# First parts stored contiguously, quarters of later loads between them, no warm-up matmuls, and feed-forward splits two to four chunks in advance, in a hybrid encoder block on 8 cores

## The chip, the cores and the metric

One Trainium2 chip; the program runs on all 8 cores, each on its own block of 256 tokens, with no exchange between them. Cores 0 to 3 are one die and 4 to 7 the other. The metric is the device time of the slowest core in microseconds (us), lower is better.

## The reference, cut to what matters

```python
h = _rmsnorm(x, norm1_w[layer])
proj = h @ w_in[layer]                      # 1024 -> 768 (attention) + 2048 (recurrence)
ya = _swa_sink_attention(qa, ka, va, ...)   # banded, 2 chunks of 64
yb = _hgrn2(qb, fb, ib, gb, ...)            # gated linear recurrence over 2048 tokens
x = x + (jnp.concatenate([ya, yb], axis=-1) @ w_out[layer])
h = _rmsnorm(x, norm2_w[layer])
gate, up = jnp.split(h @ w_gate_up[layer], 2, axis=-1)
x = x + ((jax.nn.silu(gate) * up) @ w_down[layer])
```

All of it is float32. The state of the recurrence at a block's start needs the columns F (gates) and I (values) of every earlier token, so each core computes these two projections for all blocks before its own; the other columns it needs for its own block alone (and K and V for one block before).

## The kernel before, in words

**Products.** TensorE multiplies float32 as three products of halves: each weight and each input is split into a rounded part "hi" (type fp32r) and the rest "lo", and hi*hi, lo*hi and hi*lo are added in PSUM. ScalarE makes the hi of a weight chunk (line 669; in parts, line 681), VectorE subtracts to get lo (line 1183; in parts, line 1197), and TensorE waits for the lo. A chunk is 128 partitions x 2048 floats, 1 MB; the weights are cut into 48 of them on the host, and ten slots in SBUF hold them in turn.

**Order.** A plan written out by hand, `make_plan`, is a list of steps; each engine walks the whole list and emits what is its own of every step, in that order. Its waits are semaphores. All loads are issued by SyncE in the plan's order.

**The start.** SyncE loads the constants (`consts`: identity matrix, norm weights, rotary tables and more, 1388 bytes a partition), then the core's own input block x0 (8 slices of 128 features, in five transfers) interleaved with the parts of the first four chunks F0, F1, I0 and I1: a chunk is loaded in four parts, each 2048 bytes of a partition's 8192. Then `causal` (a mask), the chunk KV, the input block before (x1), QA0, QA1 and Q0, whole. TensorE runs seven matmuls on constants that are already there (`WARM_UP`, line 951), then projection F: for each of the 8 slices k it waits for the lo of weight part k and of input slice k (steps `xw`, "proj F", "proj2 F"). Then I0 (four parts), then step `ss`: a product of the sums of squares, which VectorE has reduced from x*x in one instruction of step `acc` (line 1204, tile `sq_sums`) that stands between its splits of I0 and of I1. Then I1, with `rsT` (the reciprocal roots turned and spread, tile `rs_bc`) in its middle, then KV. The first product of KV reuses the PSUM banks of F, so it waits until VectorE has scaled F out of them (step `fev`, line 1226, tile `f_o`), which stands behind VectorE's split of KV.

**The rest** until about 300 us are seven more rounds of F and I for the earlier blocks, with attention and the own block's recurrence between; then the output projection (`wo`), the second norm (`xa`, `xb`, `xd`, `h2`, `hl`) and the feed-forward: 22 products "gu" (gate and up of 128 channels, one chunk each), and 22 products "dn" (two to a chunk). After each "gu" ScalarE copies the small half out of PSUM (`small_part`, line 855), VectorE adds it (`gu_sum`, line 1445), ScalarE takes SiLU (line 858), VectorE multiplies (line 1449), and both split the result. The PSUM banks of "gu" alternate in two pairs: product n waits for the `gu_sum` of product n-2. The splits of feed-forward chunks stand `SPLIT_AHEAD` = 4 chunks before the product that uses them:

```python
while done < min(len(FFN_CHUNKS), used + SPLIT_AHEAD):
```

x1 is loaded by line 590, whole chunks by line 564, parts by line 567, slices of x0 by line 578, the constants by line 569.

Of the kernel before, what the change touches and what calls it, by code (L numbers as in the profile page):

```python
# [31 lines left out]
ROUNDS = SEQ // TB  # L32
KT = D // P
# [25 lines left out]
WARM_UP = 7  # L59
# [263 lines left out]
def build_in(nc, ctx, dram, out):  # L323
# [212 lines left out]
    def _(sp):  # L536
# [29 lines left out]
        def load_part(name, k):  # L566
            sp.dma_start(w_raw[SLOT[name]][:, PART[k]], dram["w"][CHUNKS.index(name), :, PART[k]]).then_inc(first_w_loaded[name][k], 16)  # L567

        sp.dma_start(consts[:], dram["consts"]).then_inc(consts_in, 16)
        for step in PLAN:  # L570
            kind = step[0]
            if kind == "load":
                load(step[1])
            elif kind == "xload":
                r, s = step[1], step[1] % 2
                if r == 0:
                    for part, (k0, k1) in enumerate(FIRST_X):
                        sp.dma_start(x_raw[s][:, k0:k1, :], dram["xT"][r, :, k0:k1, :]).then_inc(first_x_loaded[part], 16)
                        for k in range(k0, k1):
                            load_part(FIRST[k // KH], k % KH)  # L580
                    for name in FIRST[2:]:
                        for k in range(KH):
                            load_part(name, k)
                    sp.dma_start(causal[:], dram["causal"]).then_inc(causal_in, 16)
                else:
# [4 lines left out]
                    sp.dma_start(x_raw[s][:], dram["xT"][r]).then_inc(x_loaded[s], 16)  # L590
# [277 lines left out]
    def _(pe):  # L868
# [82 lines left out]
        for _ in range(WARM_UP):  # L951
            pe.matmul(st_bank[:], block_starts[:, 0:P], block_starts[:], start=True, stop=True)
# [604 lines left out]
```

## Time and profile before

| | us |
|---|---|
| median of 3 runs | 517.41 |
| lowest, highest | 515.76, 533.44 |
| the profiled execution, own time | 516.14 |
| its span, slowest core (core 7) | 514.0 |
| its spans over all cores | 510.1 to 514.0 |

Times in the trace count from the start of the span. The span is that of one core, from its first to its last instruction; the execution's own time is 2.1 us longer. The rows are read in the prediction. "PE" is TensorE, "DVE" VectorE, "ACT" ScalarE, "POOL" GpSimd, "SP" SyncE; "x<-DVE w_lo L1183" behind an idle time names who ended it.

### The profile page before, as it was taken

What the parts mean: (1) busy time and instruction counts of PE and PEld (TensorE: products, weight loads), DVE (VectorE), ACT (ScalarE), POOL (GpSimd) and SP (SyncE); (2) the same over time, 40 slices, a digit from 0 to 9 for tenths busy, and PEclk for the clock granted to TensorE, in tenths of its full rate; (3) what the DMA queues carried; (4) which work ended last, traced back from release to release, by engine and by line L of the source; (5) the groups of instructions that cost most, each with busy time, mean ns of one, the idle gap of its engine ahead of it and who ended that gap; (6) DMA issues with size and microseconds to landing.
All of it is one profiled execution on the core that took longest, in us unless ns stands there. A gap on an engine that the chain in (4) does not pass through costs nothing.

```text
span 514.0 us, 7592 instructions; the slowest of 8 cores (510.1 to 514.0 us)
## 1 busy us (share of the span) xinstructions
PE 491.6 (96%) x3018; PEld 435.5 (85%) x3018; DVE 316.2 (62%) x478; ACT 271.3 (53%) x447; POOL 21.1 (4%) x34
## 2 busy tenths in 40 slices
PE   3799999999999999989999999989999999999997
PEld 1788899988898998979898888878888888888885
DVE  1586753689668287954856647666764666566513
ACT  2468553557765273666667643755555364535511
POOL 2200000000000004000000010000000000000000
PEclk8799999999999999998999999999999999999999
DMA  6994435020200202020003584643366336644002
GB/s 94 252 338 154 164 124 205 2 82 1 83 2 0 83 2 82 2 82 1 1 2 142 212 268 157 246 151 110 149 247 226 147 128 236 246 156 159 13 1 82
DMA packets 11554, 62.07 MB, mean 121 GB/s; under 512 B 1280, under 2 KB 1792, under 8 KB 4864
## 3 DMA queue, kind: packets, MB, share of 16 engines
q1 hardware_dynamic: 11520, 61.59, 35.1%
q8 instruction: 24, 0.39, 0.3%
q14 instruction: 10, 0.08, 0.0%
HBM read 60.54 MB, written 1.05 MB: 120 GB/s over the span
## 4 chain that ended last, share of the span: by engine, by line
PE 52%; issue 34%; ACT 3%; DVE 3%; DMA 2%; POOLq 2%; DVEq 2%; SPq 1%; POOL 0%; ACTq 0%
PE misc L947 11%; PE pj L878 8%; PE pj L879 8%; PE pj L880 8%; PE misc L948 6%; PE st_bank L947 4%; DMA x_raw<-xT 2%; PE st_bank L948 2%; POOLq L618 2%; DVE w_lo L1183 2%; DVEq L1227 1%; SPq L567 1%; DVEq L1252 1%; PE st_bank L992 1%; PE misc L1131 1%
## 5 line engine op out<-in xcount | busy, mean ns | idle before, releaser
L1183 DVE TENSOR_TENSOR w_lo<-w_raw,w_hi 128x2048 fp32r<-128x2048 f32 x44 | 99.6, 2289 | 44.0 <-ACT w_hi L669 44.0
L878 PE MATMUL pj<-x_hi,w_hi 128*128 128x256 f32 x320 | 94.6, 296 | 9.0 <-DVE w_lo L1197 8.7
L947 PE MATMUL misc<-h_lo_hi,w_hi 128*128 128x512 f32 (+1 forms) x272 | 95.3, 395 | 0.2 <-DVE w_lo L1183 0.2
L879 PE MATMUL pj<-x_lo,w_hi 128*128 128x256 f32 x320 | 92.4, 289 | 0.0
L880 PE MATMUL pj<-x_hi,w_lo 128*128 128x256 f32 x320 | 92.2, 288 | 0.0
L669 ACT ACTIVATE w_hi<-w_raw 128x2048 fp32r<-128x2048 f32 x44 | 82.4, 1904 | 8.0 <-DMA w_raw<-w 7.8
L948 PE MATMUL misc<-h_lo_hi,w_lo 128*128 128x256 f32 (+1 forms) x272 | 75.4, 277 | 0.0
L878 PEld LDWEIGHTS pj<-x_hi,w_hi 128*128 128x128 f32 x320 | 63.4, 198 | 11.6 <-DVE w_lo L1197 10.6
L878 PE MATMUL pj<-w_hi,x_hi 128*128 128x512 f32 (+1 forms) x168 | 64.3, 382 | 0.2 <-DVE f_o L1226 0.2
L879 PEld LDWEIGHTS pj<-x_lo,w_hi 128*128 128x128 f32 x320 | 63.5, 198 | 0.0
L880 PEld LDWEIGHTS pj<-x_hi,w_lo 128*128 128x128 f32 x320 | 63.3, 198 | 0.0
L880 PE MATMUL pj<-w_hi,x_lo 128*128 128x512 f32 (+1 forms) x168 | 63.0, 375 | 0.0
L879 PE MATMUL pj<-w_lo,x_hi 128*128 128x512 f32 (+1 forms) x168 | 62.8, 374 | 0.0
L947 PEld LDWEIGHTS misc<-h_lo_hi,w_hi 128*128 128x128 f32 x272 | 51.1, 188 | 12.2 <-DVE w_lo L1183 0.4
L948 PEld LDWEIGHTS misc<-h_lo_hi,w_lo 128*128 128x128 f32 x272 | 51.4, 189 | 0.4
L880 PEld LDWEIGHTS pj<-w_hi,x_lo 128*128 128x128 f32 x168 | 31.6, 188 | 5.9
L878 PEld LDWEIGHTS pj<-w_hi,x_hi 128*128 128x128 f32 x168 | 31.7, 188 | 5.7 <-issue 0.6
L879 PEld LDWEIGHTS pj<-w_lo,x_hi 128*128 128x128 f32 x168 | 31.7, 189 | 5.2
L947 PE MATMUL st_bank<-h_lo_hi,w_hi 128*128 128x512 f32 (+1 forms) x96 | 32.5, 388 | 2.1 <-DVE gu_sum L1445 1.4
L878 PE MATMUL pj<-w_hi,a_hi 128*128 128x512 f32 x88 | 34.5, 392 | 0.0
L879 PE MATMUL pj<-w_lo,a_hi 128*128 128x512 f32 x88 | 34.5, 392 | 0.0
L880 PE MATMUL pj<-w_hi,a_lo 128*128 128x512 f32 x88 | 34.2, 389 | 0.0
(197 smaller groups left out, 735.7 us busy)
## 6 DMA issues: line engine op xcount, KB each, us to landing
w_raw<-w SPq DMA_DIRECT2D x44, 1024.0 KB, 6.2
x_raw<-xT SPq DMA_DIRECT2D x7, 1024.0 KB, 4.9
w_raw<-w SPq DMA_DIRECT2D x16, 256.0 KB, 12.4
x_mid<-x_own SPq DMA_DIRECT2D x1, 1024.0 KB, 4.9
y<-x_mid SPq DMA_DIRECT2D x4, 256.0 KB, 2.1
x_raw<-xT SPq DMA_DIRECT2D x3, 256.0 KB, 11.0
n2w<-n2w SPq DMA_DIRECT2D x1, 512.0 KB, 6.0
x_raw<-xT SPq DMA_DIRECT2D x2, 128.0 KB, 7.6
```

The lines of the kernel that those rows point to most:

```text
L567: sp.dma_start(w_raw[SLOT[name]][:, PART[k]], dram["w"][CHUNKS.index(name), :, PART[k]]).then_inc(first_w_loaded[name][k], 16)
L618: pool.drain()
L669: act.activation(w_hi[s][:], w_raw[s][:], ACT.Copy).then_inc(w_hi_ready, 1)
L878: pe.matmul(to, still[0], moving[0], start=start, stop=False, skip_group_check=True)
L879: pe.matmul(to, still[0], moving[1], start=False, stop=False, skip_group_check=True)
L880: return pe.matmul(to, still[1], moving[0], start=False, stop=stop, skip_group_check=True)
L947: pe.matmul(halves[:, :, rows], still_hi, h2_both[:, :, k, rows], start=start, stop=False, skip_group_check=True)
L948: return pe.matmul(halves[:, 0, rows], still_lo, h2_hi[:, k, rows], start=False, stop=stop, skip_group_check=True)
L992: last = pe.matmul(st_bank[:, h * P:(h + 1) * P], wn[h // 2][:, h % 2, t, :], i_nat[:, t, h * P:(h + 1) * P], start=(r == 1 and h == 0 and ...
L1131: last = pe.matmul(to[:, kk * P:(kk + 1) * P], xn[:, t, k * P:(k + 1) * P], rs_diag[:, t, :], start=True, stop=True)
L1183: dve.tensor_tensor(w_lo[s][:], w_raw[s][:], w_hi[s][:].bitcast(F32), ALU.subtract).then_inc(w_ready, 1)
L1227: dve.drain()
```

## The change

- **Storage.** The parts of F0, F1, I0 and I1 and the slices of x0 get tensors of their own in device memory (`w_first`, `x_first`), in which each part lies in one piece: 256 KB in rows of 2048 bytes one behind another, where before the rows stood 8192 bytes apart. The partition side of the transfers, and the sizes of their rows, stay as they were.
- **Load order.** Only the 8 norm weights a partition of `consts` (32 bytes) are loaded first, with a semaphore of their own (`n1w_in`). KV is loaded in quarters, one behind each part of F1, and x1 in quarters, one behind each part of I0; then comes the rest of `consts`, then I1. VectorE's `acc` and ScalarE's `rsT` now wait for the rest of `consts` (`consts_in`).
- **Warm-up.** The seven matmuls are gone.
- **Feed-forward.** The second chunk (GU1) is split ahead of the second half of the norm instead of behind it, and the advance is 2 chunks at first, 3 from the fourth chunk used on and 4 from the eighth.

```diff
-CONST_WIDTH = {"ident": P, "n1w": KT, "gnw": 1, ...
+CONST_WIDTH = {"n1w": KT, "ident": P, "gnw": 1, ...
...
-    add(("wo", 3, 1, 1), ("xa", 1, 1), ("xb", 1), ("gu_early",), ("xd", 1), ("h2", 1, 0), ("h2", 1, 1), ("hl", 1, 0), ("hl", 1, 1))
-    split(FFN_CHUNKS[1])
+    add(("wo", 3, 1, 1), ("xa", 1, 1), ("wh", FFN_CHUNKS[1]), ("xb", 1), ("gu_early",), ("xd", 1), ("wl", FFN_CHUNKS[1]), ("h2", 1, 0), ("h2", 1, 1), ("hl", 1, 0), ("hl", 1, 1))
...
-            while done < min(len(FFN_CHUNKS), used + SPLIT_AHEAD):
+            while done < min(len(FFN_CHUNKS), used + min(SPLIT_AHEAD, 2 + used // 4)):
...
-            sp.dma_start(w_raw[SLOT[name]][:, PART[k]], dram["w"][CHUNKS.index(name), :, PART[k]]).then_inc(first_w_loaded[name][k], 16)
+            sp.dma_start(w_raw[SLOT[name]][:, PART[k]], dram["w_first"][FIRST.index(name), k]).then_inc(first_w_loaded[name][k], 16)
...
-        sp.dma_start(consts[:], dram["consts"]).then_inc(consts_in, 16)
+        sp.dma_start(consts[:, 0:KT], dram["consts"][:, 0:KT]).then_inc(n1w_in, 16)
...
-                        sp.dma_start(x_raw[s][:, k0:k1, :], dram["xT"][r, :, k0:k1, :]).then_inc(first_x_loaded[part], 16)
+                        sp.dma_start(x_raw[s][:, k0:k1, :], dram["x_first"][k0:k1].rearrange("k p t -> p k t")).then_inc(first_x_loaded[part], 16)
                         for k in range(k0, k1):
                             load_part(FIRST[k // KH], k % KH)
-                    for name in FIRST[2:]:
-                        for k in range(KH):
-                            load_part(name, k)
+                            if k >= KH:
+                                load_kv_quarter(k - KH)
+                    for k in range(KH):
+                        load_part("I0", k)
+                        load_x1_quarter(k)
+                    sp.dma_start(consts[:, KT:], dram["consts"][:, KT:]).then_inc(consts_in, 16)
+                    for k in range(KH):
+                        load_part("I1", k)
...
-        for _ in range(WARM_UP):
-            pe.matmul(st_bank[:], block_starts[:, 0:P], block_starts[:], start=True, stop=True)
...
             elif kind == "acc":
 
                 r = step[1]
+                if r == 0:
+                    dve.wait_ge(consts_in, 16)
```

SyncE's queue before, from the third transfer of x0 slices on (`w_raw1` is F1, `w_raw2` I0, `w_raw3` I1, `w_raw8` KV, `w_raw4` QA0, `x_raw0` x0, `x_raw1` x1; 128x512 is a part or quarter, 128x2048 a whole chunk):

```order
8 L578 DMA x_raw0_106<-xT 128x512
9 L567 DMA w_raw1_82<-w 128x512 x2
10 L578 DMA x_raw0_106<-xT 128x512
11 L567 DMA w_raw1_82<-w 128x512 x2
12 L567 DMA w_raw2_85<-w 128x512 x4
13 L567 DMA w_raw3_88<-w 128x512 x4
14 L584 DMA causal_49<-causal 128x128
15 L564 DMA w_raw8_103<-w 128x2048
16 L590 DMA x_raw1_107<-xT 128x2048
17 L564 DMA w_raw4_91<-w 128x2048
```

And now, from the third part of I0 on:

```order
22 L566 DMA w_raw2_85<-w_first 128x512
23 L574 DMA x_raw1_107<-xT 128x512
24 L566 DMA w_raw2_85<-w_first 128x512
25 L574 DMA x_raw1_107<-xT 128x512
26 L594 DMA consts_50<-consts 128x339
27 L566 DMA w_raw3_88<-w_first 128x512 x4
28 L597 DMA causal_49<-causal 128x128
29 L563 DMA w_raw4_91<-w 128x2048
```

The whole of x1 and, ahead of it, the whole of KV moved in front of the last parts of I0 and of all of I1; the rest of the constants, which was first, stands behind them.

VectorE's queue before, around the second half of the norm and the first "gu" (`w_lo3` is the split of GU1, `w_lo7` of GU2, `w_lo4` of DN0, `w_lo5` of GU3):

```order
276 L1434 TENSOR_SCALAR rs_diag_172<-consts_50,mid_rs_74 128x128
277 L1440 TENSOR_TENSOR h2_lo_hi_166<-misc2,h2_lo_hi_166 128x4x128
278 L1440 TENSOR_TENSOR h2_lo_hi_166<-misc0,h2_lo_hi_166 128x4x128
279 L1183 TENSOR_TENSOR w_lo3_89<-w_raw3_88,w_hi3_90 128x2048
280 L1183 TENSOR_TENSOR w_lo7_101<-w_raw7_100,w_hi7_102 128x2048
281 L1183 TENSOR_TENSOR w_lo4_92<-w_raw4_91,w_hi4_93 128x2048
282 L1183 TENSOR_TENSOR w_lo5_95<-w_raw5_94,w_hi5_96 128x2048
283 L1445 TENSOR_TENSOR gu_sum0_170<-small_part0_168,st_bank 128x256
284 L1445 TENSOR_TENSOR gu_sum0_170<-small_part0_168,misc1 128x256
```

And now:

```order
276 L1449 TENSOR_SCALAR rs_diag_172<-consts_50,mid_rs_74 128x128
277 L1196 TENSOR_TENSOR w_lo3_89<-w_raw3_88,w_hi3_90 128x2048
278 L1455 TENSOR_TENSOR h2_lo_hi_166<-misc2,h2_lo_hi_166 128x4x128
279 L1455 TENSOR_TENSOR h2_lo_hi_166<-misc0,h2_lo_hi_166 128x4x128
280 L1196 TENSOR_TENSOR w_lo7_101<-w_raw7_100,w_hi7_102 128x2048
281 L1460 TENSOR_TENSOR gu_sum0_170<-small_part0_168,st_bank 128x256
282 L1460 TENSOR_TENSOR gu_sum0_170<-small_part0_168,misc1 128x256
283 L1464 TENSOR_TENSOR a_raw0_175<-gate0_173,gu_sum0_170 128x256
```

The split of GU1 moved ahead of the norm's last two instructions, and one split instead of four stands between these and the first `gu_sum`. ScalarE's queue moved in the same way.

## Rows read from the trace of the kernel before

**Rows 1.** The page's first line:
```profile
span 514.0 us, 7592 instructions; the slowest of 8 cores (510.1 to 514.0 us)
```

**Rows 2.** Span and granted clock of core 5:
```profile
core 5: 511.7 us, clock 1.000
```

**Rows 3.** Windows of core 7: busy us (instructions) by engine, granted clock, DMA share, GB/s:
```profile
0.00:10.00 10.00, 3.16 (x7) 0.89 (x7) 0.48 (x1) 1.79 (x2) 2.55 (x13) 0.95 0.60 77
10.00:20.00 10.00, 5.36 (x26) 4.87 (x27) 3.53 (x6) 4.11 (x8) 2.26 (x3) 0.67 0.94 225
20.00:30.00 10.00, 9.87 (x72) 9.67 (x72) 8.15 (x14) 5.92 (x11) 1.62 (x2) 0.86 0.99 305
30.00:40.00 10.00, 10.00 (x51) 8.38 (x50) 8.28 (x8) 5.01 (x7) 0.70 (x1) 1.00 1.00 315
```

**Rows 4.** The same of core 6, 20 to 30 us:
```profile
20.00:30.00 10.00, 9.80 (x66) 8.91 (x66) 8.03 (x11) 6.22 (x11) 0.13 (x1) 1.00 1.02 338
```

**Rows 5.** DMA issues by line: count, KB each, median us from issue to landing:
```profile
w_raw<-w SPq DMA_DIRECT2D x16, 256.0 KB, 12.4
...
consts<-consts SPq DMA_DIRECT2D x1, 173.5 KB, 2.9
```

**Rows 6.** SyncE's queue in order of time, the third and fourth part of F0:
```profile
4.53 3.75 SPq L567 DMA_DIRECT2D w_raw<-w  x2
```

**Rows 7.** ScalarE in order of time, 0 to 60 us: start, us, instruction [idle before <-releaser]:
```profile
10.39 0.63 ACT L681 ACTIVATE w_hi<-w_raw 128x512 fp32r<-128x512 f32 x1 [2.06 <-DMA w_raw<-w]
...
25.70 0.63 ACT L681 ACTIVATE w_hi<-w_raw 128x512 fp32r<-128x512 f32 x1 [3.16 <-DMA w_raw<-w]
...
36.50 1.91 ACT L669 ACTIVATE w_hi<-w_raw 128x2048 fp32r<-128x2048 f32 x1 [2.32 <-DMA w_raw<-w]
```

**Rows 8.** TensorE in order of time: warm-up, first of F, of I1 and of KV:
```profile
2.64 3.16 PE L952 MATMUL st_bank<-block_starts 128*128 128x512 bf16 x7 [2.64 <-POOL block_starts L614]
...
12.02 0.58 PE L878 MATMUL pj<-x_hi,w_hi 128*128 128x256 f32 x1 [6.22 <-DVE w_lo L1197]
...
35.91 0.49 PE L878 MATMUL pj<-w_hi,x_hi 128*128 128x512 f32 x1
...
42.32 0.36 PE L878 MATMUL pj<-w_hi,x_hi 128*128 128x256 f32 x1 [0.18 <-DVE f_o L1226]
```

**Rows 9.** TensorE of core 5, the first matmul of KV:
```profile
41.35 0.35 PE L878 MATMUL pj<-w_hi,x_hi 128*128 128x256 f32 x1 [1.28 <-DVE f_o L1226]
```

**Rows 10.** VectorE of core 7 in order of time, 30 to 43 us:
```profile
30.37 3.88 DVE L1204 TENSOR_REDUCE sq_sums<-x_sq 128x256 f32<-128x2048 f32 x1
34.16 2.50 DVE L1197 TENSOR_TENSOR w_lo<-w_raw,w_hi 128x512 fp32r<-128x512 f32 x4
...
38.45 2.29 DVE L1183 TENSOR_TENSOR w_lo<-w_raw,w_hi 128x2048 fp32r<-128x2048 f32 x1 [1.72 <-ACT w_hi L669]
40.66 1.51 DVE L1226 TENSOR_TENSOR f_o<-pj,rs_bc 128x512 f32<-128x512 f32 x2
```

**Rows 11.** Windows of 1 us of core 7, where the granted clock changes:
```profile
9.00:10.00 1.00, 0.00 (x0) 0.00 (x0) 0.12 (x1) 0.00 (x0) 0.00 (x0) 0.53 0.61 172
...
19.00:20.00 1.00, 0.39 (x2) 0.39 (x3) 1.00 (x2) 1.00 (x3) 0.61 (x1) 0.66 0.97 191
...
22.00:23.00 1.00, 1.00 (x8) 1.00 (x8) 1.00 (x2) 0.51 (x1) 0.93 (x1) 0.64 0.88 268
```

**Rows 12.** TensorE of core 7 in order of time, the feed-forward's first waits:
```profile
330.10 0.50 PE L947 MATMUL misc<-h_lo_hi,w_hi 128*128 128x512 f32 x1 [0.24 <-DVE w_lo L1183]
...
337.46 0.47 PE L947 MATMUL st_bank<-h_lo_hi,w_hi 128*128 128x512 f32 x1 [1.45 <-DVE gu_sum L1445]
```

**Rows 13.** VectorE of core 7 in order of time, 322 to 337 us:
```profile
325.13 0.69 DVE L1440 TENSOR_TENSOR h_lo_hi<-misc,h_lo_hi 128x512 fp32r<-128x512 f32 x1 [2.59 <-ACT h_lo_hi L848]
...
327.76 8.90 DVE L1183 TENSOR_TENSOR w_lo<-w_raw,w_hi 128x2048 fp32r<-128x2048 f32 x4 [1.04 <-ACT w_hi L669]
336.57 0.41 DVE L1445 TENSOR_TENSOR gu_sum<-small_part,st_bank 128x256 f32<-128x256 f32 x1
```

More of the change, by code:

```diff
@@ L58 @@
 FIRST_X_STARTS = [k0 for k0, _ in FIRST_X]
-WARM_UP = 7
+QUARTERS = 4
 EXP_TABLE = "natural_log_exp_and_others"
@@ L566, in load_part, with load_kv_quarter, load_x1_quarter @@
         def load_part(name, k):
-            sp.dma_start(w_raw[SLOT[name]][:, PART[k]], dram["w"][CHUNKS.index(name), :, PART[k]]).then_inc(first_w_loaded[name][k], 16)
-        sp.dma_start(consts[:], dram["consts"]).then_inc(consts_in, 16)
+            sp.dma_start(w_raw[SLOT[name]][:, PART[k]], dram["w_first"][FIRST.index(name), k]).then_inc(first_w_loaded[name][k], 16)
+        def load_kv_quarter(q):
+            cols = slice(W_EL // QUARTERS * q, W_EL // QUARTERS * (q + 1))
+            sp.dma_start(w_raw[SLOT["KV"]][:, cols], dram["w"][CHUNKS.index("KV"), :, cols]).then_inc(w_loaded[SLOT["KV"]], 16)
+        def load_x1_quarter(q):
+            ks = slice(KT // QUARTERS * q, KT // QUARTERS * (q + 1))
+            sp.dma_start(x_raw[1][:, ks, :], dram["xT"][0, :, ks, :]).then_inc(x_loaded[1], 16)
+        sp.dma_start(consts[:, 0:KT], dram["consts"][:, 0:KT]).then_inc(n1w_in, 16)
         for step in PLAN:
@@ L572, in _ @@
             if kind == "load":
-                load(step[1])
+                if step[1] != "KV":
+                    load(step[1])
             elif kind == "xload":
@@ L589, in _ @@
                         sp.wait_ge(pj_full, proj_done("G", 0))
-                    sp.dma_start(x_raw[s][:], dram["xT"][r]).then_inc(x_loaded[s], 16)
+                    sp.dma_start(x_raw[s][:], dram["xT"][r - 1]).then_inc(x_loaded[s], 16)
             elif kind == "xmload":
@@ L661, in _ @@
         use_table(EXP_TABLE)
-        act.wait_ge(consts_in, 16)
+        act.wait_ge(n1w_in, 16)
         for step in PLAN:
@@ L683, in _ @@
                 r, s = step[1], step[1] % 2
-                act.wait_ge(x_loaded[s], 16 * ((r + 1) // 2))
+                act.wait_ge(x_loaded[s], 16 * ((r + 1) // 2 + (QUARTERS - 1) * (r % 2)))
                 act.wait_ge(acc_ready, r)
@@ L694, in _ @@
                 r = step[1]
+                if r == 0:
+                    act.wait_ge(consts_in, 16)
                 ps = wait_misc(act, step)
@@ L1173, in in_chunks @@
             return tile[:].rearrange("p h (c s) -> p (h c) s", s=CHUNK)
-        dve.wait_ge(consts_in, 16)
+        dve.wait_ge(n1w_in, 16)
         dve.wait_ge(pool_set, 1)
@@ L1200, in _ @@
                 r = step[1]
+                if r == 0:
+                    dve.wait_ge(consts_in, 16)
                 dve.wait_ge(squared, len(FIRST_X) + r)
@@ L1517, in laid_out @@
         "w": np.stack([chunk(name) for name in CHUNKS]),
+        "w_first": np.stack([chunk(name).reshape(P, KH, -1).transpose(1, 0, 2) for name in FIRST]),
         "causal": causal[:, None, :].astype(np.uint32),
@@ L1536, in laid_out @@
         each.append({
-            "xT": np.stack([turned[core - r] if r <= core else empty for r in range(ROUNDS)]),
+            "x_first": turned[core].transpose(1, 0, 2),
+            "xT": np.stack([turned[core - r] if r <= core else empty for r in range(1, ROUNDS)]),
             "x_own": blocks[core].reshape(TT, P, D).transpose(1, 0, 2),
```

8 lines of the change are left out of this document (4 added, 4 removed).

## The prediction

> **What bounds the kernel now.** I read first the page's head: the span is 514.0 us on core 7 [rows 1]; the profiled execution took 516.14 us, 1.3 less than the median of the runs, 517.41. All sums below are made against 516.14. Then the windows of 10 us. TensorE is busy 3.2 of the first 10 us, and that is the warm-up, and 5.4 of the second; from 20 us on it is full or nearly so [rows 3]. So time can come only out of the start, and out of the few later waits of TensorE.
>
> The start is bound by loads. In the same windows the DMA engines are 0.60, 0.94, 0.99 and 1.00 busy, yet move 77, 225, 305 and 315 GB/s [rows 3]: at first they are busy and bring little. TensorE's first real matmul is at 12.02, after 6.2 us of idling behind the warm-up [rows 8]; ScalarE got the first weight part at 10.39, 1.6 us earlier [rows 7]. The projection KV, the last piece of the start, begins at 42.32 [rows 8]. From there to the end are 514.0 - 42.3 = 471.7 us; on core 5 it is 511.7 - 41.35 = 470.4 [rows 2, 9]. So the rest hardly depends on what the start did, and what the change is worth there is how much earlier KV begins.
>
> Two later waits belong to the feed-forward: 0.24 us for the split of GU1 at 330.10, and 1.45 us at 337.46, where the third "gu" waits for the first `gu_sum` [rows 12]. VectorE shows why: four splits in a row, 8.9 us, stood ahead of it [rows 13].
>
> **The change part by part.**
>
> *The chain from the constants to KV.* In the new order VectorE's reduction of the squares waits for the rest of the constants. Behind it on VectorE stand the four splits of I1, the mean square, the split of KV and the scaling of F; TensorE waits for the sums, then for I1's splits. Before, the reduction began at 30.37 and KV at 42.32, 12.0 us later [rows 8, 10]. The new chain: reduction 3.9, first split of I1 with its handoffs 0.8 (a quarter of the 2.50 for four, and some), then from the start of I1 to KV 42.3 - 35.9 = 6.4 less 0.3 of idling, 6.1 [rows 8, 10]. While it waits for the reduction TensorE idles over 3 us. Before, an idle stretch of 2.5 us ahead of 19.6 brought the granted clock down to 0.5 until 22.6 [rows 11]: 3.3 us at half speed, worth 1.6 us of work. I add that: 3.9 + 0.8 + 6.1 + 1.6 = 12.4. VectorE's own path is shorter: 3.9 + 2.5 + 0.2 + 2.3 + 1.5 = 10.4 [rows 10].
>
> *When the constants land.* Ahead of them and with them, SyncE now sends x0 1.05 MB, F 2.10, KV 1.05, I0 1.05, x1 1.05 and 0.17 of constants: 6.47 MB. Of these 4.37 MB come out of contiguous storage (x0, F, I0) or nearly so (the constants), and 2.10 MB (the quarters of KV and x1) are still rows of 2048 bytes 8192 apart. The small transfer at the head costs next to nothing. Neither kind was seen alone from the first microsecond, so I bound the rate. Why do I think that layout matters? The constants, 178 KB in one piece, landed 2.9 us after issue, right at the start; a part of 256 KB in distant rows took 12.4 [rows 5]. The engines' first microseconds were thus no handicap to what lay together. Upper rate: 315 GB/s, that of whole chunks [rows 3]; lower: 225, that of 10 to 20 us. I take 315 for the contiguous bytes, since they are read in one sweep like whole chunks, and 265 for the others, the middle of 225 and 305, at which distant rows went from 10 to 30 us. The issue of the constants at 0.74 and 2.9 to landing, 0.6 of it moving, gives about 2.2 as the time at which bytes flow. Sum: 2.2 + 4.37/0.315 + 2.10/0.265 = 2.2 + 13.9 + 7.9 = 24.0.
>
> A semaphore comes only with the slowest of 16 engines. KV was whole at 36.50 [rows 7]; up to it 6.54 MB had been asked for, and 0.77 + 2.25 + 3.05 = 6.07 MB had moved by 30, so 6.54 at 31.5 [rows 3]: 5.0 us of lag. For F1's third part (3.06 MB, moved by 20.1, landed 25.70) it was 5.6 [rows 3, 7]. The lag was there by 20 us, so it comes from the slow start. Ends 0 and 5.0; I take 2.5. The constants land at 26.5, KV begins at 26.5 + 0.1 + 12.4 = 39.0, 3.3 us earlier than 42.3.
>
> Ends: all at 315 and no lag, 2.2 + 20.5 = 22.7, KV at 35.2, 7.1 earlier. All at 225 with 5.0 of lag, 2.2 + 28.8 + 5.0 = 36.0, KV at 48.5, 6.2 later. Even is a landing at 29.8 for the start alone, at 31.5 with the feed-forward's gain.
>
> *More transfers.* SyncE issues 12 more in the whole start. Before it sat in two issues for 3.75 us because the engines' queues were full [rows 6]; it runs ahead of the engines either way. Cost 0; if the cover went, 12 issues of some 0.4 us lie behind 20 us of data.
>
> The Trainium skill, in "DMA: Bandwidth & Descriptors", section "Rules for kernel authors", asks for transfers of 1 MiB or more, which speaks against the quarters. Its section on the anatomy of a DMA gives 2.0 us of fixed cost to each; six transfers more for KV and x1, if they added up, would be an estimated 12 us, KV at 51. The rows say that pieces of 256 KB in a full queue still gave 305 GB/s [rows 3], so I charge none of it.
>
> The skill's "HBM Reference", section "Specifications (TRN2)", gives some 358 GB/s for each of two cores that share a stack. The trace shows less: core 7 at 305 while core 6 had 338 [rows 3, 4]. By 358 the sum would be 2.2 + 18.1 + 2.5 + 12.5, KV at 35.3 and an estimate of 507.4 us for the whole.
>
> *Warm-up.* Gone are seven matmuls, 3.16 us, off the path. The clock they may have won was lost again before the first real matmul: 0.53 granted from 9 to 10 us, with 12.02 still to come [rows 8, 11]. In the new kernel the first matmul would come near 6, at half clock, but F is then paced by data (some 1.7 us for each slice against 1.4 of TensorE's work). 0 us; at most another 1.6 if data were early.
>
> *Feed-forward.* Both waits go: 0.24 + 1.45 = 1.7 us [rows 12]. The split of GU1, 2.3 us of VectorE, moves into its idle time ahead of 325.13, which was 2.6 us [rows 13]: it fits with 0.3 to spare. One split stands ahead of the first `gu_sum` in place of four, 6.7 us less on VectorE. What is late next: nothing for GU2, whose split ends near 330. With the advance at two the next chunks are split about one product, 5.7 us, ahead of use, against 2.3 for the split. Ends: 0 and 2.4 (with other idling around it); I take 1.7.
>
> Sum: 516.1 - 3.3 - 1.7 = 511.1.
>
> **The rivals.**
>
> *A, the stream runs like core 6's.* At 338 GB/s [rows 4] for everything and no lag: 2.2 + 19.1 = 21.3, KV at 33.8, 8.5 earlier; 516.1 - 8.5 - 1.7 = 505.9. For it: contiguous storage should also keep the engines together. Against: core 7 is the slower of the two, and the slowest core is what counts.
>
> *B, slower: the reduction waits behind the quarters.* Before, it needed none of KV, x1 or the rest; now 6.47 MB come first. If the slow start is not a matter of layout (each core reaches memory cold, the packets are as small as ever), the change doesn't do what it says, the stream stays as it was, 6.47 MB have moved at 31.3, and with 2.5 of lag the constants land at 33.8. KV begins at 46.3, 4.0 later; 516.1 + 4.0 - 1.7 = 518.4 us; with the full lag 520.9. It decides from a landing later than 31.5. For it: the DMA engines were 0.60 busy in the first 10 us, so packets were slow rather than missing. Against: the 2.9 us of the constants.
>
> *C, the feed-forward gives nothing:* splits come late one by one, or the norm's last instruction is pushed back by the moved split. 0.3 us to spare is thin; then 516.1 - 3.3 = 512.8, and with half a microsecond lost at each of four chunks 514.8.
>
> **How the numbers follow.** My forecast has 0.60, with its own range 507.5 to 515; A 0.20, B 0.15, C 0.05. The range for 8 in 10 is 505.5 to 518: it takes in most of A and C and leaves out the slow end of B. 2% of 517.41, about what a measurement of this kernel can tell from no change, is 10.3 us, a time under 507.1. Faster by over 2%: all of A and a little of the forecast, 0.24. Slower by over 2%, above 527.8, is beyond the end of B: 0.01. Within: 0.75.
>
> **What would show it.** On the slowest core: first real matmul near 6; the first 10 us at 200 GB/s or more; the reduction idle until about 26.5 and ended by the constants; TensorE idle for over 3 us before the sums and at half clock behind; KV at 39; no wait of over 0.3 us in the two feed-forward places. I am wrong if the first 10 us still bring some 77 GB/s (B), if KV begins before 36 (A), or if something other than the reduction holds I1.

## The result, and the profile after

Measured side by side in 22 executions each, the changed kernel takes 518.88 us in the median, the kernel before 516.65. The ratio is 1.0047, with an interval of 1.0032 to 1.0063: a little slower, outside the predicted range and on the other side of no change. (Now and then the cores of one die run at a lower granted clock, in any of these kernels, and the execution is some 3% or more longer; such executions are counted in the two medians but in no ratio here, which leaves e5 and e10 two executions each, and where a profiled one was among them, in e9, e10 and e11, only its other cores are read.) The profiled execution took 517.69 us.

The page's first line, to be set beside [rows 1]:

```profile
span 515.5 us, 7587 instructions; the slowest of 8 cores (510.6 to 515.5 us)
```

First the windows of core 2, now the slowest, over the start; columns as in [rows 3], with finer cuts from 10 us on:

```profile
0.00:10.00 10.00, 2.01 (x9) 2.04 (x10) 2.66 (x4) 3.85 (x6) 4.10 (x15) 1.00 0.65 172
10.00:16.00 6.00, 6.00 (x45) 5.89 (x44) 4.13 (x8) 3.09 (x6) 1.28 (x2) 1.00 0.90 188
16.00:20.00 4.00, 2.89 (x22) 2.48 (x21) 0.69 (x1) 0.63 (x1) 0.00 (x0) 1.00 0.96 304
20.00:25.00 5.00, 2.57 (x12) 2.58 (x13) 2.17 (x4) 2.27 (x5) 1.04 (x1) 0.70 0.91 185
25.00:30.00 5.00, 3.37 (x21) 2.77 (x20) 1.39 (x2) 1.16 (x2) 0.00 (x0) 0.96 0.99 315
30.00:40.00 10.00, 7.34 (x30) 5.49 (x31) 7.82 (x9) 5.59 (x7) 0.31 (x1) 0.95 1.01 316
```

The first line is the promise kept: 172 GB/s where the kernel before had 77. Then come two holes, 188 GB/s from 10 to 16 us and 185 from 20 to 25, with the DMA engines 0.90 and 0.91 busy all the while. Between and behind them the same engines move 304 and 315. The first hole is on every core, 169 to 199 GB/s; the second is this deep on core 2 alone, the slowest: the others have 267 to 349 from 20 to 25 us and 249 to 297 from 25 to 30. TensorE, which in the kernel before was busy 9.87 of the ten microseconds from 20 to 30 [rows 3], now has 2.57 + 3.37 = 5.94.

Which transfers those are is seen in SyncE's queue of core 2 (start, us in the issue, destination<-source):

```profile
9.03 1.28 SPq L570 DMA_DIRECT2D w_raw<-w  x1
10.35 2.18 SPq L566 DMA_DIRECT2D w_raw<-w_first  x1
12.58 1.99 SPq L570 DMA_DIRECT2D w_raw<-w  x1
14.61 1.47 SPq L566 DMA_DIRECT2D w_raw<-w_first  x1
16.12 0.43 SPq L574 DMA_DIRECT2D x_raw<-xT  x1
...
19.66 1.11 SPq L574 DMA_DIRECT2D x_raw<-xT  x1
20.81 1.25 SPq L566 DMA_DIRECT2D w_raw<-w_first  x1
22.11 1.46 SPq L574 DMA_DIRECT2D x_raw<-xT  x1
23.61 1.07 SPq L594 DMA_DIRECT2D consts<-consts  x1
```

`w_raw<-w` are the quarters of KV, `x_raw<-xT` those of x1, and they stand between the parts of F1 and of I0. SyncE is held in the issues, as before [rows 6]: the queues are full, and what is slow is the moving. The constants are issued at 23.61, the last part of I0 at 20.81.

By kind of transfer, with KB each and the median us from issue to landing:

```profile
w_raw<-w_first SPq DMA_DIRECT2D x16, 256.0 KB, 8.8
...
w_raw<-w SPq DMA_DIRECT2D x43, 1024.0 KB, 6.4
...
x_raw<-xT SPq DMA_DIRECT2D x4, 256.0 KB, 9.4
```

The contiguous parts land 8.8 us after issue, where they took 12.4 before [rows 5]; the quarters take 10.4 and 9.4.

VectorE of core 2, the chain that had started at 30.37 [rows 10]:

```profile
31.42 0.69 DVE L1210 TENSOR_TENSOR w_lo<-w_raw,w_hi 128x512 fp32r<-128x512 f32 x1 [1.57 <-ACT w_hi L694]
32.74 0.69 DVE L1210 TENSOR_TENSOR w_lo<-w_raw,w_hi 128x512 fp32r<-128x512 f32 x1 [0.62 <-ACT w_hi L694]
33.35 3.74 DVE L1219 TENSOR_REDUCE sq_sums<-x_sq 128x256 f32<-128x2048 f32 x1
37.01 2.48 DVE L1210 TENSOR_TENSOR w_lo<-w_raw,w_hi 128x512 fp32r<-128x512 f32 x4
39.42 0.15 DVE L1232 TENSOR_SCALAR ms<-misc 128x2 f32<-128x2 f32 x1
39.70 2.33 DVE L1196 TENSOR_TENSOR w_lo<-w_raw,w_hi 128x2048 fp32r<-128x2048 f32 x1
43.32 1.52 DVE L1241 TENSOR_TENSOR f_o<-pj,rs_bc 128x512 f32<-128x512 f32 x2 [1.29 <-ACT rs_bc L713]
```

The squares are reduced from 33.35 on, 3 us later than before and 6.9 later than I had forecast (26.5). And the line ahead tells who held it: the reduction follows the split of I0's last part (32.74) with no idle time of its own. ScalarE had got that part only at 32.07:

```profile
32.07 0.63 ACT L694 ACTIVATE w_hi<-w_raw 128x512 fp32r<-128x512 f32 x1 [0.68 <-DMA w_raw<-w_first]
```

On core 0 alone did the constants end the wait, 0.42 us behind the splits:

```profile
31.39 0.69 DVE L1210 TENSOR_TENSOR w_lo<-w_raw,w_hi 128x512 fp32r<-128x512 f32 x1 [2.79 <-ACT w_hi L694]
32.50 3.71 DVE L1219 TENSOR_REDUCE sq_sums<-x_sq 128x256 f32<-128x2048 f32 x1 [0.42 <-DMA consts<-consts]
```

TensorE's waits in order of total time, core 2 (engine, tile and line <- whom it waited for: us in total, times, longest):

```profile
PE pj L893 <- DVE w_lo L1210: 13.8, 5, 8.0
...
PE misc L979 <- DVE sq_sums L1219: 2.0, 1, 2.0
```

13.8 us are waits for parts of the first chunks (8.0 of them ahead of the first matmul), 2.0 the wait for the sums. And TensorE at its first and last place in the start:

```profile
7.99 0.55 PE L893 MATMUL pj<-x_hi,w_hi 128*128 128x256 f32 x1 [7.99 <-DVE w_lo L1210]
...
45.39 0.28 PE L893 MATMUL pj<-w_hi,x_hi 128*128 128x256 f32 x1
```

The first real matmul comes 4.0 us earlier than at 12.02 [rows 8], yet KV begins at 45.39 where it was 42.32. By core, 0 to 7, KV begins at 45.8, 43.0, 45.4, 43.6, 43.4, 42.5, 41.6 and 43.0; before it was 41.0, 38.7, 40.6, 38.8, 38.0, 41.4, 38.9 and 42.3. The mean went from 40.0 to 43.5, 3.5 later. From KV to the end are 515.5 - 45.4 = 470.1 us, 1.6 less than the 471.7 of before: most of that is the feed-forward, whose first stretch reads

```profile
318.00:345.00 27.00, 25.83 (x176) 23.46 (x176) 17.46 (x23) 15.67 (x23) 0.55 (x1) 1.00 0.56 195
```

and in the kernel before, on core 7,

```profile
318.00:345.00 27.00, 24.63 (x162) 21.76 (x161) 18.63 (x21) 17.00 (x21) 0.55 (x1) 1.00 0.49 180
```

TensorE is busy 25.83 us in place of 24.63. 1.2 us of idle time are gone: 3.5 - 1.2 = 2.3 us, and 0.47% of 516.65 is 2.4.

### The profile page after: what moved, and what is told of

Its sections match the earlier page's. It is cut to its first block, busy times and chain, and to the rows that moved or that the text cites. A ratio compares the mean times of both kernels' runs of the same rounds, so it can differ in the third digit from the quotient of the medians.

```text
span 515.5 us, 7587 instructions; the slowest of 8 cores (510.6 to 515.5 us)
## 1 busy us (share of the span) xinstructions
PE 490.0 (95%) x3011; PEld 435.7 (85%) x3011; DVE 316.0 (61%) x478; ACT 271.9 (53%) x447; POOL 21.0 (4%) x34
## 4 chain that ended last, share of the span: by engine, by line
PE 49%; issue 37%; ACT 3%; DVEq 3%; DVE 3%; POOLq 2%; DMA 2%; SPq 1%; POOL 0%; ACTq 0%
PE misc L962 12%; PE pj L893 7%; PE pj L894 7%; PE pj L895 7%; PE misc L963 6%; PE st_bank L962 4%; PE st_bank L963 2%; DVEq L1242 2%; POOLq L631 2%; DMA x_raw<-x_first 2%; DVEq L1267 1%; PE st_bank L1005 1%; PE misc L1083 1%; DVE x_mid L1472 1%; PE misc L995 1%
## 6 DMA issues: line engine op xcount, KB each, us to landing
w_raw<-w SPq DMA_DIRECT2D x4, 256.0 KB, 10.4
```

## The experiments

A ratio is to the kernel before; below 1 is faster. GB/s are over the cores that I read, a single number is the slowest core's. "Reduction" is the start of VectorE's first reduction, "KV" of KV's first matmul, each over the cores. In the kernel before the reduction starts at 26.8 to 30.4 (30.4 on core 7) and KV at 38.0 to 42.3.

| kernel | ratio | interval | GB/s, 0-10 | GB/s, 10-16 | reduction | KV |
|---|---|---|---|---|---|---|
| changed | 1.0047 | 1.0032-1.0063 | 172-182 | 169-199 | 31.1-33.4 | 41.6-45.8 |
| e1 quarters gone | 0.9811 | 0.9784-0.9837 | 171 | 295-321 | 21.2-22.1 | 33.5-34.1 |
| e2 constants early | 1.0047 | 1.0029-1.0065 | 171 | 181 | 32.2-34.0 | |
| e3 quarters contiguous | 0.9934 | 0.9913-0.9954 | 176 | 303-320 | 27.2-28.7 | 38.6-41.1 |
| e4 storage alone | 0.9849 | 0.9824-0.9873 | 175-187 | 298-317 | 21.3-22.4 | 34.1-35.0 |
| e5 quarters 10240 apart | 0.9948 | 0.9923-0.9973 | 178 | 313-342 | 26.3-28.3 | 37.4-40.6 |
| e6 feed-forward alone | 0.9958 | 0.9941-0.9975 | 74 | 188 | 30.3 | |
| e7 no warm-up, alone | 1.0003 | 0.9988-1.0017 | | | | |
| e8 order alone | 1.0161 | 1.0136-1.0186 | 47-85 | 130-224 | 33-40.9 | 43.9-51.3 |
| e12 rows 10240 apart, alone | 0.9831 | 0.9802-0.9859 | 185-198 | 301-326 | 20.3-21.1 | 32.2-34.7 |

**e1: the changed kernel with KV and x1 loaded whole, behind I1.** Are the quarters the loss?

```diff
-                if step[1] != "KV":
-                    load(step[1])
+                load(step[1])
...
-                            if k >= KH:
-                                load_kv_quarter(k - KH)
...
-                        load_x1_quarter(k)
...
-                elif r > 1:
+                else:
```

> The changed kernel with KV and x1 loaded whole again, behind I1, the rest unchanged (contiguous parts, constants split, no warm-up, new feed-forward). Theory D (depth): I0's last part and the rest of the constants stood 2.1 MB deeper because of the quarters, at some 0.28 MB/us 7 us. Without them the reduction starts near 25 instead of 31 to 33, and KV near 38 to 39.5 (then held by the landing of the whole KV, 5.8 us ahead of it), on the slowest core, against 45.3 to 45.8: the time is about 512, ratio 0.990 to before. Rival R (rate): it is the stream that is slow, whatever stands where (many small transfers in flight, contiguous rows no better); the reduction then still starts behind 30 and the time stays within 1 us of the changed kernel's, ratio 1.004.

Measured 507.08 us, ratio 0.9811 [0.9784, 0.9837]. The slowest core's windows:

```profile
0.00:10.00 10.00, 2.80 (x13) 2.83 (x14) 2.36 (x4) 4.07 (x6) 4.40 (x15) 1.00 0.71 171
10.00:16.00 6.00, 5.67 (x45) 5.38 (x45) 4.36 (x8) 4.33 (x9) 3.03 (x3) 1.00 1.03 321
...
20.00:25.00 5.00, 5.00 (x29) 4.35 (x28) 5.00 (x4) 3.55 (x6) 0.00 (x0) 1.00 1.04 336
```

```profile
21.68 3.88 DVE L1215 TENSOR_REDUCE sq_sums<-x_sq 128x256 f32<-128x2048 f32 x1
```

The first ten microseconds are those of the changed kernel, 171 GB/s, but both holes are filled: 321 and 336 GB/s. The reduction starts at 21.68 in place of 33.35. Everything that the change lost, and 1.9% that it could have won, lies with the eight quarters. This was more than I had put on record, and KV begins 4 us earlier than I had expected.

**e2: the changed kernel with the rest of the constants ahead of I0.** My forecast had named the constants as what holds the reduction.

```diff
+                    sp.dma_start(consts[:, KT:], dram["consts"][:, KT:]).then_inc(consts_in, 16)
                     for k in range(KH):
                         load_part("I0", k)
                         load_x1_quarter(k)
-                    sp.dma_start(consts[:, KT:], dram["consts"][:, KT:]).then_inc(consts_in, 16)
```

> The changed kernel with the rest of the constants loaded right behind F1 and its KV quarters, ahead of I0. The prediction's step said that the reduction waits for the constants. Theory D1: it does, and they alone were late: the reduction starts 3 us or more earlier, ratio below 0.999. Rival D2: the last part of I0, which lands just ahead of the constants, holds the splits in front of the reduction, so that it starts within 0.5 us of where it did (31 to 33.4) and the time within 0.7 us, ratio 1.003 to 1.006.

Ratio 1.0047 [1.0029, 1.0065], to the fourth digit that of the changed kernel; the reduction starts at 32.2 to 34.0. Whether the constants stand ahead of I0 or behind it doesn't matter; the reduction comes behind I0's splits in VectorE's order, and I0's last part is what is late.

**e3: the changed kernel with the quarters of KV and x1 read from contiguous copies**, in the same places of the queue. Is it the place or the layout?

```diff
-            ...dram["w"][CHUNKS.index("KV"), :, cols]...
+            ...dram["kv_q"][q]...
...
-            ...dram["xT"][0, :, ks, :]...
+            ...dram["x1_q"][q]...
```

> The changed kernel with the quarters of KV and x1 stored contiguously too, same order of loads. Theory L (layout): the windows of 180 to 190 GB/s at 10 to 16 and 20 to 25 us are the quarters with rows 8192 bytes apart; contiguous, the stream keeps 280 or more from 5 us on, the reduction starts 4 to 6 us earlier, near 27, ratio 0.993 to 0.997. Rival: the dips come from something else (two cores of a pair at once, or many transfers in flight), and the reduction starts within 1 us of 31 to 33, ratio 1.003 to 1.006.

Ratio 0.9934 [0.9913, 0.9954]. On its slowest core the two holes read

```profile
10.00:16.00 6.00, 6.00 (x47) 5.92 (x47) 3.61 (x8) 4.10 (x8) 2.14 (x2) 1.00 0.99 303
20.00:25.00 5.00, 4.89 (x33) 4.30 (x32) 2.10 (x4) 1.87 (x4) 0.00 (x0) 1.00 1.03 325
```

```profile
27.64 3.70 DVE L1219 TENSOR_REDUCE sq_sums<-x_sq 128x256 f32<-128x2048 f32 x1
```

303 and 325 GB/s for the same bytes in the same order. So the loss has two parts of about the same size. Layout: 1.0047 to 0.9934, 1.13% or 5.8 us. Place: 0.9934 to 0.9811, 1.23% or 6.4 us, for 2.10 MB that stand ahead of what TensorE needs; at 315 GB/s they take 6.7. (e1 differs from e3 in the size of these loads too, whole chunks for quarters; the two were not taken apart.)

**e4: the kernel before with the contiguous storage and nothing else.**

```diff
-...dram["xT"][r, :, k0:k1, :]...
+...dram["x_first"][k0:k1].rearrange("k p t -> p k t")...
...
-...dram["w"][CHUNKS.index(name), :, PART[k]]...
+...dram["w_first"][FIRST.index(name), k]...
```

> The kernel before with contiguous storage of F0, F1, I0, I1 and x0 alone: order of loads, warm-up and feed-forward as before. Theory D: storage by itself gains what the first 10 us bring more (some 1 MB, 3 to 4 us): first matmul near 8, KV at 37.5 to 39 on the slowest core against 41 to 42, ratio 0.992 to 0.994. Rival R: the stream behind 10 us gives it back, KV at 41 or later, ratio 0.999 or more.

Ratio 0.9849 [0.9824, 0.9873], 7.8 us and more than expected. KV begins at 34.1 to 35.0, where 37.5 to 39 had been expected. Of the parts of the change this is the one that pays most.

**e5: the changed kernel with KV and x1 quarters from copies whose rows are 10240 bytes apart** in place of 8192. Not contiguous: each row of 2048 bytes has a gap of 8192 behind it.

```diff
-            ...dram["w"][CHUNKS.index("KV"), :, cols]...
+            ...dram["kv_padded"][:, cols]...
...
+        "kv_padded": np.pad(chunk("KV").reshape(P, W_EL), ((0, 0), (0, 512))),
```

> The changed kernel, whose quarters of KV and x1 come from copies in which the rows stand 10240 bytes apart in place of 8192 (2048 bytes of padding behind each row); order and sizes of all transfers unchanged. Theory P (pitch): rows of 2048 bytes at a distance that is a power of two meet in the same parts of memory; with another distance the windows from 10 to 16 and 20 to 25 us bring 280 GB/s or more, the reduction starts at 27 to 29 as with contiguous quarters, ratio 0.992 to 0.996. Rival C (contiguity): rows that don't lie together are slow at any distance; 10 to 16 us bring under 200 GB/s, the reduction starts at 31 to 34, ratio 1.003 to 1.006.

Ratio 0.9948 [0.9923, 0.9973], beside the 0.9934 of e3, with overlapping intervals. On its slowest core:

```profile
10.00:16.00 6.00, 6.00 (x38) 6.00 (x38) 5.02 (x8) 3.32 (x7) 1.20 (x2) 1.00 0.98 324
20.00:25.00 5.00, 5.00 (x32) 4.23 (x31) 2.47 (x4) 1.89 (x3) 0.00 (x0) 1.00 1.01 322
```

324 and 322 GB/s. Rows of the same size, as many of them, and further apart: they go as fast as contiguous ones. So it is not the scatter that costs. The distance of 8192 is what is left, with one reservation: every fast version, contiguous or padded, also reads these bytes from a tensor of their own, and a separate copy with rows 8192 apart was not tried. Against the tensor as the cause speaks that the old one gave 305 and 315 GB/s between 20 and 40 us [rows 3].

**e9 and e12: the kernel before with the rows of its first parts and of x0 10240 bytes apart**, nothing else changed. The same question for the first 10 us.

```diff
-...dram["w"][CHUNKS.index(name), :, PART[k]]...
+...dram["w_padded"][FIRST.index(name), :, PART[k]]...
...
+        "w_padded": np.stack([np.pad(chunk(name).reshape(P, W_EL), ((0, 0), (0, 512))) for name in FIRST]),
```

> The kernel before with rows 10240 bytes apart in place of 8192 in the first loads (copies of F0, F1, I0, I1 and x0 padded by 2048 bytes a row), not contiguous; all else as before. Theory P: the distance alone made the start slow; 175 GB/s or more in the first 10 us, 300 or more from 10 to 16, KV at 34 to 36, ratio 0.983 to 0.987, as with contiguous storage (0.985). Rival C: contiguity did part of it, ratio 0.988 or more.

> The same kernel as in the run before it of this edit, now for a ratio: the kernel before with nothing changed but the distance between rows in device memory, 10240 bytes in place of 8192, for the loads of x0 and of the first chunks. Theory P (the distance of 8192 bytes is the cost, contiguity adds nothing): the ratio to the kernel before is that of contiguous storage, 0.9849, within 0.003; the first 10 us bring over 170 GB/s, KV begins at 32 to 35. Rival (contiguity gives the larger part): a ratio of 0.990 or more. Rival (the copy's distance also helps later loads, or the earlier start is not passed on): spans on the cores outside 501 to 505 us.

The first gave no ratio, only its profile: spans of 502.4 to 504.6 us and KV at 32.0 to 34.0 on cores 0, 1 and 4 to 7, where 34 to 36 had been expected for KV. The second gave 0.9831 [0.9802, 0.9859]. Its slowest core is again core 7, so that the first line stands right beside the 77 GB/s of [rows 3]:

```profile
0.00:10.00 10.00, 5.05 (x16) 2.77 (x17) 2.21 (x4) 4.06 (x6) 3.98 (x15) 1.00 0.70 188
10.00:16.00 6.00, 5.98 (x45) 5.78 (x45) 5.07 (x8) 4.81 (x11) 3.38 (x3) 1.00 0.98 308
```

188 GB/s in place of 77, with 2048 bytes of padding behind every 8192. The ratio is at least as good as that of contiguous storage (0.9849): what contiguity brings over distance alone can't be told from nothing. Nor was that a clean comparison: in the contiguous storage x0's three transfers of two slices go in pieces of 1024 bytes and not of 2048 as before, which the description of the change leaves out (e4 has 2560 packets under 2 KB, the kernel before and e12 1792). The spans, 503.4 to 505.8 us, are a little above what the expectation allowed at their upper end.

**e8: the kernel before with the new load order alone**, all rows 8192 bytes apart, old warm-up, old feed-forward.

> The kernel before with the new order of loads alone: 8 norm weights first, KV and x1 in quarters, the rest of the constants behind I0 and x1; all storage as before, so every part is in rows 8192 bytes apart; warm-up and feed-forward as before. Theory D (depth and layout add up): the order alone costs what the changed kernel lost against the one with whole loads, some 11 us, as the stream under it is slower still: the reduction starts at 35 to 37, KV at 47 to 49, ratio 1.012 to 1.018. Rival: strided quarters hurt only where they stand between contiguous parts; then the reduction starts at 32 to 34 and the ratio is 1.005 or less.

Ratio 1.0161 [1.0136, 1.0186], 8.3 us slower. Its slowest core:

```profile
0.00:10.00 10.00, 3.17 (x7) 0.88 (x7) 0.48 (x1) 1.79 (x2) 2.55 (x13) 1.00 0.57 56
10.00:16.00 6.00, 2.99 (x13) 2.70 (x13) 2.05 (x3) 1.66 (x3) 0.61 (x1) 1.00 0.83 130
```

```profile
40.87 3.73 DVE L1223 TENSOR_REDUCE sq_sums<-x_sq 128x256 f32<-128x2048 f32 x1
```

The reduction starts at 40.87 there, 7.5 us later than in the changed kernel; 35 to 37 had been expected, and it is 33.0 to 40.9 over the cores. The order by itself is a loss. With contiguous first parts around it, it is a bigger one: from e1 to the changed kernel, 0.9811 to 1.0047, it costs 12.2 us. So storage and order don't add up, and the small net effect hides a gain of 1.5% and a loss of over 2%.

**e6: the kernel before with the feed-forward's part alone.**

> The kernel before with the feed-forward part of the change alone (GU1's split ahead of the norm's second half, the advance of two to four). From the windows of the changed kernel I expect 1.2 us less: the waits of 1.45 and 0.24 us go, the wait ahead of 'gu' for the norm grows from 0.7 to 1.2. Ratio 0.997 to 0.999. Rival: in the old start it gives nothing, or costs because of splits that come late; ratio 1.000 or more and TensorE busy less than 25.5 us of 318 to 345.

Ratio 0.9958 [0.9941, 0.9975]. TensorE's idle time there is the same as in the changed kernel:

```profile
318.00:345.00 27.00, 25.83 (x171) 23.43 (x170) 17.67 (x23) 17.96 (x23) 0.55 (x1) 1.00 0.55 195
```

25.83 against 24.63, so 1.2 us, and 1.2 of 516 is a ratio of 0.9977, just outside the interval. The rest of the 2.2 us isn't in this window. Nor is it in TensorE's busy time on core 7 from 50 to 318 us or from 345 to 460, which is within 0.2 us of the kernel before in each stretch of some 50 us. The cause stays open; in the profiled execution KV begins at 36.9 to 41.7 where it was 38.0 to 42.3, though nothing of the start was changed. That storage and feed-forward add up speaks for a real gain: 0.9849 x 0.9958 = 0.9808, and e1, which has both, has 0.9811.

**e7: the kernel before without the warm-up.**

> The kernel before without its seven warm-up matmuls. The clock that they win is lost before the first real matmul near 12 us, so F's first matmuls are spaced 0.21 us in both, KV begins at 41 to 42.5 on the slowest core and the ratio is 0.999 to 1.001. Rival: TensorE's later clock depends on them, F's first slices run slower, and KV begins 0.5 to 1.5 us later, ratio 1.001 to 1.003.

Ratio 1.0003 [0.9988, 1.0017]: nothing, within 0.9 us either way.

**e10 and e11: e1 with GU1's split behind the last two instructions of the norm on VectorE**, and the same with seven warm-up matmuls.

```diff
-... ("xd", 1), ("wl", FFN_CHUNKS[1]), ("h2", 1, 0), ("h2", 1, 1), ("hl", 1, 0), ("hl", 1, 1))
+... ("xd", 1), ("h2", 1, 0), ("h2", 1, 1), ("hl", 1, 0), ("hl", 1, 1), ("wl", FFN_CHUNKS[1]))
```

> The changed kernel with whole KV and x1 behind I1, and VectorE's split of GU1 behind the norm's last two instructions in place of ahead of them. Theory: in the changed kernel that split pushed the norm's last instruction back, so that TensorE's wait ahead of the second half of 'gu' 0 grew from 0.7 to 1.2 us; behind them it is 0.7 again and GU1 is still split in time (it ends near 5 us behind the norm, TensorE needs it 4 us behind): 0.3 to 0.5 us less than the kernel with whole loads (ratio 0.981), 0.980. Rival: GU1 then comes late by as much as is saved, ratio 0.981 and a wait for w_lo of 0.3 us or more.

> The same with the seven warm-up matmuls back. The first real matmul now comes near 7.5 to 8.5, before the clock that they win is lost (it was gone at 9 in the kernel before). Theory W: on the cores where they raise the clock F's first slices run at full speed, KV begins 0.3 to 1 us earlier there, but not on all cores, and the slowest core decides: ratio within 0.001 of e10. Rival: every core gains 1 us or more, ratio 0.978 or less.

In the changed kernel, and in e1, TensorE waits 1.17 us for `h_lo_hi` ahead of GU1, since the split that was moved up stands in its way on VectorE:

```profile
326.54 2.29 DVE L1196 TENSOR_TENSOR w_lo<-w_raw,w_hi 128x2048 fp32r<-128x2048 f32 x1 [0.88 <-ACT w_hi L682]
328.75 1.28 DVE L1455 TENSOR_TENSOR h_lo_hi<-misc,h_lo_hi 128x512 fp32r<-128x512 f32 x2
```

```profile
329.58 0.36 PE L962 MATMUL st_bank<-h_lo_hi,w_hi 128*128 128x256 f32 x1 [1.17 <-DVE h_lo_hi L1455]
```

In e10 that wait is 0.68, as it was before the change, and the one for `w_lo` has not come back:

```profile
315.15 0.36 PE L958 MATMUL st_bank<-h_lo_hi,w_hi 128*128 128x256 f32 x1 [0.68 <-DVE h_lo_hi L1451]
```

The ratio is 0.9797 [0.9759, 0.9835], spans of 501.6 to 502.5 us on cores 0 to 5, where e1 has 502.4 to 504.2. This is the fastest version, but half a microsecond over e1 is not resolved by the ratios. e11 gave no ratio; its cores 0 to 5 have 501.3 to 502.6 us. The warm-up is worth nothing here either, so far as that tells.

## Why the prediction was wrong

**The step that failed is "when the constants land"**, and in it most of all the term 2.10/0.265 = 7.9 us for the quarters. By the windows of core 2 the kernel moved 1.72 + 1.13 + 1.22 + 0.92 = 4.99 MB up to 25 us; the remaining 1.48 of the 6.47 MB took another 4.7 at 315, so they had moved at 29.7 and not at 24.0, 5.7 us late. Two rates were wrong. The first 10 us hold no quarters (2.10 MB stand ahead of the first one) and brought 1.72 MB where my sum, 315 GB/s from 2.2 us on, had 2.46: 2.3 us late. The other 2.65 MB of contiguous bytes take 8.4 us at 315, and of the 19.7 us from 10 on 11.3 are left for the quarters. That is an estimate of 186 GB/s for them, close to the two holes, and 3.4 us more than forecast. In e3, with the quarters contiguous, it is 1.76 + 1.82 + 1.33 + 1.62 = 6.53 MB by 25, so 6.47 at 24.8, and the same reckoning leaves 6.5 us for the quarters. Between the two kernels the rows of the quarters thus cost 4.9 us. I had taken 265 as the middle of two windows in which distant rows went late in the start. The rows had a third window, the 77 GB/s of 0 to 10, and I had read it as the layout's cost where the change removes it, but left it out where the change adds distant rows. My lower bound, 225, was too high for the same reason.

**With the quarters contiguous the forecast's numbers come out, in part by chance.** In e3 the reduction starts at 27.64 on the slowest core, KV at 38.6 to 41.1, and the time is 512.3 us; forecast were 26.5, 39.0 and 511.1. There too the first 10 us were 2.2 us slower than in my sum, and the quarters, at about 323 GB/s and not 265, gave 1.4 of that back. The sign hangs on the quarters' rows: with them slow the kernel is slower than before, with them fast, in e3 and e5, it is faster. The lag was 3.7 us in place of 2.5 on core 2: I0's last part needs the 6.47 MB less 0.43, which had moved at 28.3, and ScalarE had it at 32.07.

**What holds the reduction was named wrongly.** I wrote that it waits for the constants, and had it that way in the whole reckoning. The last part of I0 is one transfer of a quarter and 170 KB ahead of them, so that the number comes out nearly the same; e2 shows that the constants were no cause. What follows, and what I missed: the quarters delay not only a wait that the change adds, but the parts of F1, I0 and I1 themselves, for which TensorE was waiting all through the start. With the constants ahead of I0 the time was the same (e2).

**The chain from there to KV, 12.4 us:** 12.0 on core 2 (33.35 to 45.39), 13.3 on core 0. Right for the slowest cores, though TensorE idled 2.0 us ahead of the sums on core 2 and not over 3. The other cores show what the clock's part is: cores 1, 5, 6 and 7, whose granted clock stayed at 1.00 here, took 10.4 to 10.5 us, which is the sum that I had for VectorE's own path, and cores 0, 2, 3 and 4, whose clock fell, 12.0 to 13.3. I had put 1.6 us for it. The idle time was much the same, 2.1 us, on cores 1, 4, 5, 6 and 7; only on core 4 of these did the clock fall. On core 2 the granted clock stood at 1.00 up to 39 us, TensorE idled from about 35.2 to 37.2, and it fell to 0.5 and came back only past 42:

```profile
36.00:37.00 1.00, 0.00 (x0) 0.00 (x0) 1.00 (x1) 0.81 (x3) 0.00 (x0) 1.00 1.12 331
...
39.00:40.00 1.00, 1.00 (x4) 0.80 (x3) 0.86 (x3) 0.00 (x0) 0.31 (x1) 0.54 0.94 328
...
41.00:42.00 1.00, 1.00 (x4) 0.75 (x3) 1.00 (x1) 0.00 (x0) 0.00 (x0) 0.50 0.86 352
42.00:43.00 1.00, 1.00 (x7) 0.96 (x6) 0.03 (x1) 0.10 (x1) 0.00 (x0) 0.75 0.35 147
```

0.5 is the lower of the two levels, 1.2 GHz.

**The start's layout.** Right in its direction, and the 2.9 us of the constants [rows 5] was the evidence that bore. I expected 200 GB/s or more in the first 10 us and got 172 to 182, and a first matmul near 6 where it came at 7.5 to 8.3.

**More transfers, cost 0.** Right, but they are seven and not twelve: ahead of QA0 the kernel before issues 25 transfers and the changed one 32 (a line of the queue's list can stand for several). e3 has them all and streams at 303 to 332 GB/s from 10 to 25 us. The Trainium skill's rule in "DMA: Bandwidth & Descriptors", "Rules for kernel authors", that transfers should be of 1 MiB or more, doesn't bear on this start: 256 KB pieces in a full queue went at 303 and 325 GB/s in e3's two windows above, and e1 had 321 from 10 to 16 us, with such pieces too, and 336 from 20 to 25, with whole chunks among them: little more. The 2.0 us of fixed cost stand in that page's anatomy of a transfer issued by GpSimd; here SyncE issues them, and they don't add up, for at 303 GB/s e3 moves a piece of 256 KB every 0.9 us.

The skill's "HBM Reference", "Specifications (TRN2)", gives some 358 GB/s for each of two cores that share a stack. With all eight cores loading, the stretches shown here without distant rows have 303 to 336 behind the first 10 us, so it was too high by 6% or more for them. It is no ceiling for one core over a few microseconds: five cores of the kernel before had 364 to 382 GB/s from 25 to 30 us.

**Warm-up 0.** Right (e7).

**Feed-forward -1.7.** 1.2 by the window. Both waits went, as forecast, but the moved split pushed `h_lo_hi` back: its wait rose from 0.68 to 1.17, 0.5 us. That was my rival C's second half, and it takes part of the gain only. "It fits with 0.3 to spare" had the split end in time for the first `h_lo_hi`; ScalarE's split of GU1, which it must await, came too late for it (0.88 us of idling ahead of 326.54).

**The rivals.** The outcome is on B's side, and that its time, 518.4, is close to the measured one is in part chance, for B's mechanism is not the one that ran: the slow start is a matter of layout, the change does what it says, and the first 10 us rose from 77 to 172 GB/s. What B had right is the place, the reduction behind the quarters, and the point from which it decides: a landing later than 31.5. A was too low, for the stream did not run at 338 GB/s: the first 10 us brought 172 to 182, and the quarters were slow. That e1 comes near A's numbers, KV at 33.5 to 34.1 and 507.08 us against 33.8 and 505.9, is chance: e1 has 2.10 MB less ahead of its reduction, and A had counted them.

**What stays open:** why rows 8192 bytes apart go at 77 GB/s in the first 10 us and at over 300 late in the start of the kernel before, and what of the memory's arrangement makes that distance a bad one; only 2048 bytes (contiguous), 8192 and 10240 were tried. Time since the start is not the only thing that differed: the slow stretches held parts that stood between transfers from another tensor (x0 and F before, F1 and KV now), the fast ones of the kernel before I0's and I1's parts one behind another. But the changed kernel's 304 from 16 to 20 us fell among such quarters too. No run kept the distance and changed that, or kept it in a separate copy. And 1 us of the feed-forward's gain.

## What to carry to other kernels

A transfer that is put ahead of others costs its bytes at the stream's rate to everything behind it, as soon as the stream is what the start waits for: 2.10 MB for a later use cost 6.4 us here. A small net effect can hide two large ones; try the parts of a change each by itself before it is judged, here 0.9849, 1.0161, 0.9958 and 1.0003. And where DMA engines are busy but bring little, try another distance between the rows before the data is laid out anew: padding alone, in a copy of the data, was worth all of the contiguous storage.

## What was not expected of the hardware

Rows of 2048 bytes that stand 8192 bytes apart in device memory brought 77 GB/s in the first 10 us on core 7, with all eight cores loading; 10240 bytes apart, 188; contiguous, 183 (e4, core 7). Later, between contiguous parts, the 8192 held two stretches of core 2 to 188 and 185 GB/s where 10240 gave 324 and 322, and contiguous 303 and 325, on the slowest core of each. The DMA engines show as 0.90 busy or more in these later stretches either way, and in the first 10 us 0.60 at 77 GB/s against 0.70 at 188: their busy share hardly tells a slow stretch from a fast one, only the bytes do.

The slow rate is not shared evenly. Core 6 of the kernel before has, beside the 77 of core 7 [rows 3],

```profile
0.00:10.00 10.00, 3.07 (x7) 0.89 (x7) 0.67 (x2) 2.42 (x3) 2.55 (x13) 0.94 0.59 102
```

and in each of the pairs 0 and 1, 2 and 3, 4 and 5, 6 and 7 one core has 96 to 106 and the other 77 to 79. e6 and e7 have the same split, 89 to 107 against 71 to 75, not always with the same core ahead. With contiguous or padded rows it is gone: 172 to 182 in the changed kernel, 185 to 198 in e12.
